# Differential attention maps: score plus stored penalty and its row minimum in one VectorE instruction

**Profile.** The page is one execution under the profiler, slowest core; times in us unless marked ns, Lnnn a source line. Parts: engine busy times, 40 slices in busy tenths (PEclk is TensorE's granted clock), DMA queues, the critical chain, the costliest instruction groups (busy, mean ns, idle before and its releaser), DMA issues.

```text
span 921.1 us, 17859 instructions
## 1 busy us (share of the span) xinstructions
PE 891.8 (97%) x7390; PEld 859.4 (93%) x7390; DVE 670.0 (73%) x870; ACT 541.8 (59%) x840; POOL 316.3 (34%) x280
## 2 busy tenths in 40 slices
PE   5999999999999999999999999989999999999998
PEld 5899999999999999999999999968888989999998
DVE  5988877887777777868888776678895587755442
ACT  4477556457877864476665444557687674544431
POOL 5623323444377721176655111210003552112100
PEclk9999999999999999999999999998999999999999
DMA  9754555666686678844988878423243449755560
GB/s 365 293 213 179 184 194 219 233 232 251 230 308 241 252 258 311 289 168 141 342 305 288 306 285 284 153 92 138 92 138 122 153 150 335 269 206 174 175 225 24
DMA packets 36112, 203.02 MB, mean 220 GB/s; under 512 B 4928, under 2 KB 6080, under 8 KB 17216
## 3 DMA queue, kind: packets, MB, share of 16 engines
q1 hardware_dynamic: 36032, 201.89, 61.2%
HBM read 200.82 MB, written 1.05 MB: 219 GB/s over the span
## 4 chain that ended last, share of the span: by engine, by line
PE 64%; issue 15%; DVE 10%; ACT 5%; POOL 4%; DMA 1%; SPq 0%; DVEq 0%; ACTq 0%; POOLq 0%
PE acc L1160 56%; ACT w_hi L734 3%; DVE ada_w L1481 2%; POOL rt L622 1%; PE m L1160 1%; POOL ul L628 1%; DMA ada_w<-in_ada_tiles 1%; PE m L1243 1%; PE acc L1123 1%; DVE qk L1727 1%; DVE fr L1447 1%; POOL maps L678 1%; DVE w_lo L1423 1%; DVE rt L1722 1%; DVE maps L1721 1%
## 5 line engine op out<-in xcount | busy, mean ns | idle before, releaser
L1423 DVE TENSOR_TENSOR w_lo<-raw,w_hi 128x2048 fp32r<-128x2048 f32 (+1 forms) x141 | 313.3, 2223 | 129.8 <-ACT w_hi L734 129.6
L1160 PE MATMUL acc<-uh,w_hi 128*128 128x256 f32 x1320 | 374.7, 284 | 4.3 <-POOL ul L628 1.9
L1160 PE MATMUL acc<-ul,w_hi 128*128 128x256 f32 x1320 | 367.5, 278 | 0.0
L1160 PE MATMUL acc<-uh,w_lo 128*128 128x256 f32 x1320 | 367.3, 278 | 0.0
L734 ACT ACTIVATE w_hi<-raw 128x2048 fp32r<-128x2048 f32 x141 | 266.3, 1888 | 77.4 <-PE acc L1160 77.4
L1160 PEld LDWEIGHTS acc<-uh,w_hi 128*128 128x128 f32 x1320 | 250.0, 189 | 11.4 <-issue 4.8
L1160 PEld LDWEIGHTS acc<-ul,w_hi 128*128 128x128 f32 x1320 | 249.9, 189 | 0.4 <-issue 0.2
L1160 PEld LDWEIGHTS acc<-uh,w_lo 128*128 128x128 f32 x1320 | 249.7, 189 | 0.0
L1160 PE MATMUL acc<-hidl,w_hi 128*128 128x256 f32 x432 | 119.2, 276 | 0.0
L1160 PE MATMUL acc<-hidh,w_hi 128*128 128x256 f32 x432 | 119.2, 276 | 0.0
L1160 PE MATMUL acc<-hidh,w_lo 128*128 128x256 f32 x432 | 119.2, 276 | 0.0
(11 more groups left out here) (369 smaller groups left out, 1602.9 us busy)
## 6 DMA issues: line engine op xcount, KB each, us to landing
raw<-in_tiles SPq DMA_DIRECT2D x137, 1024.0 KB, 5.6
colw<-in_ada_cols SPq DMA_DIRECT2D x80, 512.0 KB, 5.5
ada_w<-in_ada_tiles SPq DMA_DIRECT2D x8, 1024.0 KB, 17.1
raw<-in_rest SPq DMA_DIRECT2D x4, 768.0 KB, 5.0
cact<-in_c_rows SPq DMA_DIRECT2D x2, 512.0 KB, 4.3
xT<-in_x SPq DMA_DIRECT2D x1, 1024.0 KB, 7.3
first_w<-in_tiles SPq DMA_DIRECT2D x1, 1024.0 KB, 17.1
out<-xT SPq DMA_DIRECT2D x8, 128.0 KB, 4.0
```

The lines of the kernel that those rows point to most:

```text
L1160: ins = pe.matmul(o, l, r, start=(s.k == 0 and i == 0 and not j), stop=(s.last and i == s.kts - 1 and j == 2))
L1423: dve.tensor_tensor(lo, raw_, hi.bitcast(F32), ALU.subtract).then_inc(S("lo_ready"), 1)
```

**Starting point.**

| what | value |
|---|---|
| median of 3 runs (lowest, highest) | 921.14 us (919.28, 923.37) |
| the profiled execution: its own time, its span | 923.09 us, 921.1 us |
| granted TensorE clock over the span | 0.994 of full |
| busy: TensorE, VectorE, ScalarE, GpSimd | 891.8, 670.0, 541.8, 316.3 us |
| 400 to 600 us: TensorE, VectorE, ScalarE busy | 197.96, 155.24, 111.19 of 200 us |
| 606 to 650 us: the same, granted clock | 37.87, 32.38, 28.77 of 44 us, 0.88 |
| 650 to 670 us: the same, granted clock | 20.00, 18.90, 16.95 of 20 us, 1.00 |
| 670 to 690 us: the same, granted clock | 18.86, 18.47, 17.09 of 20 us, 1.00 |
| 690 to 710 us: the same, granted clock | 19.00, 10.59, 15.99 of 20 us, 1.00 |
| 710 to 725 us: the same, granted clock | 15.00, 5.54, 7.00 of 15 us, 1.00 |

**Computes.**

```python
slopes = 2.0 ** (-8.0 * jnp.arange(1, DIFF_HEADS + 1, dtype=jnp.float32) / DIFF_HEADS)
...
dq = _rms(dq, diff_qk_g[l, 0])
dk = _rms(dk, diff_qk_g[l, 1])
...
def one_block(args):
    q1i, q2i, st = args
    qpos = st + jnp.arange(BLOCK_Q)
    dist = (qpos[:, None] - key_pos[None, :]).astype(jnp.float32)
    alibi = -slopes[:, None, None] * dist
    mask = dist >= 0
    s1 = jnp.einsum('bhqd,bhkd->bhqk', q1i, k1, preferred_element_type=jnp.float32) * scale + alibi
    s2 = jnp.einsum('bhqd,bhkd->bhqk', q2i, k2, preferred_element_type=jnp.float32) * scale + alibi
    p = (jax.nn.softmax(jnp.where(mask, s1, -jnp.inf), axis=-1)
         - lam * jax.nn.softmax(jnp.where(mask, s2, -jnp.inf), axis=-1))
    return jnp.einsum('bhqk,bhkd->bhqd', p.astype(v.dtype), v)
```

**Change tried.** The scale of the differential queries gets a minus sign, so that the scores arrive negated. ScalarE writes four tables of 384 columns, `far`, in the steps from the third of the down projection on: the distance table times minus the head's slope. For each map, two `tensor_tensor_reduce` on VectorE, of 128 and of 256 columns, add score and table and keep the row minimum, in place of one `scalar_tensor_tensor` of 384 columns and two `tensor_reduce`. The minimum is the bias of the exponential as it stands, with a scale of -1. The score products of pairs 1 to 4 wait for the minima of the pair before (`mx_done`) where they waited for its sums (`l_done`).

```diff
--- before.py
+++ after.py
@@ -245,6 +245,7 @@
     T_AT = {9: 0, 12: 1, 15: 2, 17: 3, 19: 4, 20: 5, 21: 6, 22: 7, 23: 8, 24: 9, 25: 10, 26: 11}
     PV_AT = {20: (0,), 21: (1,), 22: (2,), 23: (3,), 25: (4, 5), 26: (6, 7), 27: (8, 9), 28: (10, 11)}
     FG = start_of["fg"]
+    FAR_AT = W0 + 2
     D_LAST = max(n for n in range(NS) if steps[n].kind == "dn")
     PAIRED = {start_of["wo"]: KB - 2, first["so", 0, 0]: KB - 2, U0 + 2: N_AHEAD, G0 + 2: N_AHEAD}
     LO_NB = 1
@@ -315,6 +316,10 @@
         arena = ExitStack()
         sb("skip_gxh", [P, 8 * KB, T], F32, arena)
         gxh = sb("gxh", [P, KB, NX], F32R, arena)
+        arena.close()
+        arena = ExitStack()
+        sb("skip_far", [P, 8 * KB, T], F32, arena)
+        far = sb("far", [P, 4, 3 * P], F32, arena)
         arena.close()
         arena = ExitStack()
         uf = sb("uf", [P, KB, T], F32, arena)
@@ -864,9 +869,10 @@
                         act.wait_ge(S("mx_done"), w + 1)
                         if w >= 4:
                             act.wait_ge(S("tr_done"), product_with(w - 4) + 1)
-                        act.activation(e[:, 0:P], seg[:, b, 0:P], ACT.Exp, bias=nmx[:, b, 0:1],
+                        sign = -1.0 if w < 8 else 1.0
+                        act.activation(e[:, 0:P], seg[:, b, 0:P], ACT.Exp, bias=nmx[:, b, 0:1], scale=sign,
                                        accum_out=rs[:, w % 4, 0:1])
-                        act.activation(e[:, P:3 * P], seg[:, b, P:3 * P], ACT.Exp, bias=nmx[:, b, 1:2],
+                        act.activation(e[:, P:3 * P], seg[:, b, P:3 * P], ACT.Exp, bias=nmx[:, b, 1:2], scale=sign,
                                        accum_out=rs[:, w % 4, 1:2]).then_inc(S("ex_done"), 1)
                 for c in PV_AT.get(at - 1, ()):
                     if c < 4:
@@ -907,6 +913,9 @@
                             act.wait_ge(S("zsum_done"), zs - 2)
                         act.activation(sq[:, 2 * (zs % 2) + nb, :], xs[:, NB * (zs - 1) + nb, :],
                                        ACT.Square).then_inc(S("zsq"), 1)
+                if n - FAR_AT in range(4):
+                    slope = 2.0 ** (-8.0 * (n - FAR_AT + 1) / 4)
+                    act.activation(far[:, n - FAR_AT, :], dist_ts[:, :], ACT.Copy, scale=-slope).then_inc(S("far"), 1)
                 for nb in range(NB):
                     bank = BANK[s.banks[nb]]
                     ps, free = bank[:, 0:T], S(drained(s, nb)[0])
@@ -1263,8 +1272,10 @@
                 if at in S_AT:
                     p = S_AT[at]
                     pe.wait_ge(S("qk_done"), 4 * (p // 2 + 1))
-                    if p:
-                        pe.wait_ge(S("l_done"), 2 * p)
+                    if 0 < p <= 4:
+                        pe.wait_ge(S("mx_done"), 2 * p)
+                    elif p:
+                        pe.wait_ge(S("l_done"), 2 * p - 8)
                     fox = p >= 4
                     q, k = (qk[:, 8 + p - 4, :], qk[:, 12 + p - 4, :]) if fox else (qk[:, p, :], qk[:, 4 + p, :])
                     if fox:
@@ -1491,7 +1502,7 @@
             dve.tensor_reduce(small[:, 3:4], lamw[:, 2, :], AX_X, ALU.add).then_inc(S("lam_dots"), 1)
 
             link(dve.tensor_scalar(small[:, 6:7], qk_gain[:, 0:1], HD ** -0.5, None, ALU.mult))
-            link(dve.tensor_scalar(small[:, 7:8], qk_gain[:, 2:3], HD ** -0.5, None, ALU.mult))
+            link(dve.tensor_scalar(small[:, 7:8], qk_gain[:, 2:3], -HD ** -0.5, None, ALU.mult))
             link(dve.tensor_scalar(small[:, 8:9], dn_gain, 1.0 - LAM_INIT, None, ALU.mult))
             for half in range(2):
                 link(dve.tensor_copy(dsk[half * HD:(half + 1) * HD, :], hb[half * HD:(half + 1) * HD, 2, half:HEADS:2]))
@@ -1550,21 +1561,25 @@
                         L = seg[:, b, :]
                         dve.wait_ge(S("s_done"), m + 1)
                         if m < 8:
-                            slope = 2.0 ** (-8.0 * (m // 2 + 1) / 4)
-                            link_l(dve.scalar_tensor_tensor(L, dist_ts[:, :], slope, bank[:, 0:3 * P], ALU.mult, ALU.add), m)
+                            if m == 0:
+                                dve.wait_ge(S("far"), 4)
+                            dve.tensor_tensor_reduce(L[:, 0:P], bank[:, 0:P], far[:, m // 2, 0:P], 1.0, -NEG, ALU.add,
+                                                     ALU.min, nmx[:, b, 0:1])
+                            dve.tensor_tensor_reduce(L[:, P:3 * P], bank[:, P:3 * P], far[:, m // 2, P:3 * P], 1.0, -NEG,
+                                                     ALU.add, ALU.min, nmx[:, b, 1:2]).then_inc(S("mx_done"), 1)
                         else:
                             f = m - 8
                             dve.scalar_tensor_tensor(L[:, 0:P], bank[:, 0:P], fcum[:, 0, f:f + 1], mask_ts[:, 0:P],
                                                      ALU.add, ALU.add)
                             link_l(dve.scalar_tensor_tensor(L[:, P:3 * P], bank[:, P:3 * P], fcum[:, 1, f:f + 1],
                                                             mask_ts[:, P:3 * P], ALU.add, ALU.add), m)
-                        dve.tensor_reduce(nmx[:, b, 0:1], L[:, 0:P], AX_X, ALU.max, negate=True)
-                        dve.tensor_reduce(nmx[:, b, 1:2], L[:, P:3 * P], AX_X, ALU.max, negate=True)\
-                           .then_inc(S("mx_done"), 1)
+                            dve.tensor_reduce(nmx[:, b, 0:1], L[:, 0:P], AX_X, ALU.max, negate=True)
+                            dve.tensor_reduce(nmx[:, b, 1:2], L[:, P:3 * P], AX_X, ALU.max, negate=True)\
+                               .then_inc(S("mx_done"), 1)
 
             def link_l(ins, m):
                 ins.then_inc(S("l_done"), 1)
-                dve.wait_ge(S("l_done"), m + 1)
+                dve.wait_ge(S("l_done"), m - 7)
 
             def late_f(i, nb):
```

**Predicted.** The prediction took TensorE to set the time, with VectorE's 1.8 us saving mostly slack; 0.5 us of a wait and a few tenths from earlier exponentials gave 921.1 - 0.8 = 920.3 us, between 917.8 and 922.6.

**Outcome.** The edit hardly moved the run time (-0.35%).

| | before | after |
|---|---|---|
| median of 8 runs each (lowest, highest) | 920.78 us (919.13, 923.37) | 917.65 us (916.68, 919.89) |
| ratio, 95% interval | | 0.9965 (0.9953, 0.9977) |
| profiled execution: time, span | 923.09, 921.1 us | 919.89, 918.2 us |
| granted clock of that execution | 0.994 | 0.996 |
| VectorE busy, ScalarE busy | 670.0, 541.8 us | 666.1, 543.2 us |

The change takes off 3.1 us, about 0.35%.

What follows compares the result with a forecast made beforehand.

Steps and rivals of the forecast that it cites:

- TensorE sets the time, and VectorE's saving is mostly slack: Differential maps, 621 to 661 us: TensorE, busy 20.00 of 20.00 us from 650 to 670, bounds the time.
- two waits for VectorE's norms: TensorE's waits around the maps: 2.5 us once, ahead of any map, and 0.5 us once, near 681 us.
- late wait of 0.5 us near 681 us: TensorE's wait for a VectorE norm behind the maps; its 0.5 us may come off.
- 0.23 us a map, 1.8 us over eight: VectorE's saving on the differential maps: fused instructions of 0.38 and 0.51 us, 0.89 us a map.
- the part of a fused instruction that doesn't shrink: VectorE's fused instructions: about 0.25 us stays whatever the columns, scaling down from 1024 columns at 1.28 us.
- 0.5 us and a few tenths: What comes off the time: 0.5 us of the wait near 681 us, a few tenths from exponentials starting earlier.
- copies on ScalarE: Four copies in the down projection, where ScalarE is busy 111 of 200 us: cost nothing or some tenths.
- later waits of the score products: Score products waiting for the pair before's minima come some 10 us later, so that costs nothing.
- likeliest way to slower: Copies delay the weight stream and fused PSUM reads take 0.7 us or more: about 923 us; slower by over 0.5%, chance 0.05.

**Why the prediction was wrong.**

The main cause of the measured 3.1 us is VectorE's time in the stretch of the differential maps. The fused instructions save 0.55 us a map, 4.4 us in all, and VectorE was behind there, with TensorE waiting on it. With two reductions of no use added behind each map, so that VectorE is as long busy as before while all else is changed, the kernel took 921.47 us, where before took 921.72 us on the same chip and the changed kernel 917.88. Part of that comes through TensorE's clock. Among runs of equal mean granted clock, VectorE's time is worth 1.7 to 2.1 us and the other parts of the change together 0.6 to 0.8 us. The forecast let only 0.8 us come off. That the time missed the forecast range was a narrow thing: a second set of 8 runs had 917.88 us, just inside it. The mechanism was wrong all the same.

- **"TensorE sets the time, and VectorE's saving is mostly slack": wrong, and the step that failed.** It rested on a busy time of 20.00 in 20.00 us from 650 to 670, and on two waits for VectorE's norms. The same list of waits held a third one, 1.8 us for the log forget gates that VectorE makes behind two of the maps, a norm and a low part, and the forecast left it out. It fell to 0.7 us, which is 1.1 us, the saving of two maps. A late wait of 0.5 us near 681 us went as well, as the forecast allowed. That TensorE sets the time from 650 to 670 us was right: nothing came off there. But the time that the maps of that stretch saved was not lost, it came off at the next wait, near 681 us. (The forecast also has TensorE not busy for 10.3 us from 606 to 725 us; the table's rows give 8.3.)
- **"0.23 us a map, 1.8 us over eight": too small by more than half.** It took the part of a fused instruction that doesn't shrink, 0.25 us, from one of 1024 columns, and counted that one to the end of its accumulator read. So counted, 128 and 256 columns take 0.30 and 0.43 us, but the next instruction starts 0.08 us before that end. Start to start, 128 columns cost 0.22 and 256 cost 0.35 us, so a map costs 0.57 us where 0.89 were forecast. Taken alone this would not have mended the sum, which let 0.5 us and a few tenths through, whatever was saved.
- **Where it comes off.** With two maps fused, those ahead of the forget gates, 1.4 us came off at a mean clock of 0.998 (8 runs) and 0.4 us at 0.996 (3 runs), with the six others fused 0.7 us at either. The whole change gives 2.6 us at clock 1.000 (919.62 less 917.04) and 2.9 at 0.998. At 0.998 the two parts fall 0.8 us short of the whole, at 1.000, with 1 and 3 runs, they don't (2.4 and 0.7 us); whether they add to more together is open. It isn't that one wait alone either: with the sums of the forget gates moved 2.8 us later that wait was gone, but 1.2 and 1.0 us of new waits stood at TensorE's next products and the kernel was 1.0 us slower at clock 0.998 (922.18 us by median); on top of that the change still gave 2.2 us by median. So VectorE has a backlog up to about 681 us, and a saving ahead of that shortens the wait that stands behind it.
- **The clock, which the forecast had not in it.** Behind the 1.78 us wait the granted clock fell to half for 6.8 us in the profiled run of before, and likewise with VectorE's time given back; behind the 0.7 us wait it did not. Over the runs, the kernels with the long wait (before, the one with pair 1 left as it was, the one with the time given back) had a mean clock of 0.994 or less in 15 of 78 runs and below 0.998 in 38, those with the short wait or none at that point in 0 and 9 of 52. In the pooled means, 921.55 us for 54 runs of before and 917.80 for 16 of after, 3.75 us apart, about 1.1 us is this; the rest, 2.6 us, is there at equal clock. Why it falls in one run and not in another is not shown, and one kernel with a 1.7 us wait had no fall in its profiled run.
- **The copies on ScalarE and the later waits of the score products cost nothing: right.** The offset between the traces was 0.60 us from 473 us, ahead of the copies, to 611 us, and no wait of TensorE for the minima is listed.
- **The likeliest way to slower, fused instructions of 0.7 us or more out of PSUM, did not come:** they took 0.29 and 0.42 us.

What stays open: in the traces 1.9 us come off without the clock (1.1 at the wait for the forget gates, 0.7 up to 681 us, 0.1 behind), which fits the 1.7 to 2.1 us of VectorE's time; the time at equal clock fell by 2.6 to 2.9. Of the 0.6 to 0.8 us that the other parts of the change seem to bring, 0.1 to 0.2 us lies outside the profiled span: device time less span is 1.86 and 1.92 us in the mean in the two sets of runs of before, and 1.71 to 1.74 in each kernel with the tables. Where the rest comes off no trace shows.

**What to carry to other kernels.**

Read every wait of the busy engine on the engine that is changed, in the order of time, and ask of each what the other engine did ahead of it; a small chain behind the changed instructions can be what is waited for. Where an engine is behind, moving the waiting point may only move the wait, as it did here, while taking work off the engine shortens it. And a wait in a dense stretch costs more than itself if the clock falls behind it, so compare runs of equal granted clock before putting a few microseconds down to a cause.

**What the runs showed of the hardware.**

- A fused add-and-minimum with one operand in PSUM and one in SBUF costs nearly what a plain reduction costs: 0.29 us for 128 columns and 0.42 for 256, against 0.29 and 0.41 for the reductions, and the accumulator read of 0.08 us hides in it but for some hundredths. By source line of after (count, least, median and greatest ns):

```profile
...
L1566 DVE CUSTOM_DVE_ANT_0 maps<-m,far x8: 284/287/292, 622.2 to 656.7; 128x128 f32<-128x128 f32 x8
...
```

```profile
...
L1568 DVE CUSTOM_DVE_ANT_0 maps<-m,far x8: 419/420/422, 622.4 to 656.9; 128x256 f32<-128x256 f32 x8
...
```

- One of 1024 columns with both operands in SBUF took 1.20 us to the start of its read (313.73 to 314.93 us), near what the step from 128 to 256 columns (0.13 us) would give, 0.35 + 6 x 0.13 = 1.13 us. Whether the place of the operands or the length makes the difference was not tried.
- A wait of 1.7 to 1.8 us on TensorE amid dense matmuls was followed by 6.8 us at 1.2 GHz in two of three profiled runs; behind one of 0.7 us at the same place it was seen in none of three. Near 620 us, behind waits of 1.7 and 2.5 us that the change leaves alone, the clock fell in seven of eight profiled runs, for 3.4 us in six and for 6.8 us in one. Each 0.002 of mean clock came with 0.9 to 1.7 us of time (before: 919.62, 921.27, 922.13 us at 1.000, 0.998, 0.996).
